# MLP of a hybrid decoder step: two blocks of 512 prompt tokens, and the 32 sample tokens as stationary tiles

## The chip, the core and the metric

The kernel runs on one core of a Trainium2 chip. TensorE (PE in the profile, PEld for its weight loads) multiplies, VectorE (DVE) and ScalarE (ACT) work element by element, GpSimd (POOL) helps them, and SyncE (SP) issues most of the DMA transfers. Matrix results land in PSUM, eight banks of 512 float32 per partition. The metric is the time of one execution on the device, in microseconds (us); less is better.

## What is computed

One inference step of a two-layer trunk over 1024 prompt tokens and 32 sample tokens (8 sequences of 4), model width 1024. Layer 0 is an mLSTM mixer, layer 1 a sliding-window attention; each is followed by the same MLP with its own weights, and the MLP is what changes:

```python
def sq_relu_mlp(x, w_up, w_down):        # w_up 1024 x 4096, w_down 4096 x 1024
    h = jax.nn.relu(x @ w_up)
    return (h * h) @ w_down
# in each layer, after the mixer:
x = x + sq_relu_mlp(rmsnorm(x, norm_ffn[l]), w_up[l], w_down[l])
```

All of it is float32. Between the two layers the residual stream is projected to the shared keys and values ("KV" below), and at the end comes a last RMSNorm.

## The kernel before

**Layout.** All 1056 tokens are columns. `x_res` holds the residual stream as 8 chunks (`k`) of 128 features by 1056 tokens. A product with a float32 weight is made of three products in the faster float32r format: `w_hi` times `x_hi`, `w_hi` times `x_lo`, `w_lo` times `x_hi`, where `hi` is a value rounded to float32r and `lo` the rest. The 1056 columns are three blocks (`TB`) of 352 (`TN`), one PSUM bank each.

**Slabs.** The weights arrive in slabs of 128 x 1024 (512 KB) in `w_raw`, which has two slots. For each slab ACT rounds `w_raw` to `w_hi` (L688), DVE subtracts to get `w_lo` (L1036), and PE multiplies. An up slab gives one group of 128 hidden features from 8 chunks; a down slab gives two groups of 128 outputs from 4 chunks each. Either way it is 8 chunk steps of nine matmuls, 72 in a slab: `chunk` goes through the three products and inside each through the three blocks of columns. SP loads slab s once `lo_split` says that slab s-2 was split.

**The MLP.** The hidden width is taken in 8 blocks (`NB`) of 512, each four up slabs and four down slabs; `walk_mlp` sets the order, with up of block f+1 ahead of down of block f, and a hardware loop of three turns around most of it. Both layers together are 128 slabs. Behind an up group, DVE scales by `rstd` (L1060), ACT takes the relu (L850), DVE squares by a multiplication (L1398), ACT rounds to `h_hi` (L852), DVE makes `h_lo` (L1400). Behind a down group DVE adds into `x_res` (L1067). Groups alternate between two sets of three banks, so PE may start a group once the group before the last was read (`out_taken`).

**Around it.** The norm's sum of squares is formed from ACT's squares (L698) of each chunk and POOL's running sum (L964), and PE adds it over the partitions during chunks 4 and 6 of the first slab behind it (L1640, L1641, L1644). Those ones-matrix products are plain float32, which the trace shows as two passes for one matmul. `x_hi` and `x_lo` of the next norm are made by `prepare` (L708, L1042), one chunk for each finished row of the last down block. The gates' small projection at the start uses the same function `slab` as the MLP.

**In the attention** the 32 sample queries are already the stationary operand once: four 32-column tiles side by side, with 128 moving columns of plain float32 (L1953). PSUM banks of the projections there follow `att_block`.

## Time and profile before

| | us |
|---|---|
| median of 3 runs | 2502.69 |
| lowest, highest | 2500.77, 2505.36 |
| the profiled execution | 2495.87 |
| its span, first to last instruction | 2496.7 |

The profiled execution is 0.3% under the median. The rows further down come from it. Its page gives the busy time of each engine, the granted clock of TensorE, the chain of work that ended last, and the costliest groups of instructions; the timeline, the stretches and the list of waits are closer views of the same trace. A row of the timeline can merge several instructions of one kind: its length then runs from the start of the first to the end of the last, and since matmuls are pipelined and each record is longer than the distance to the next, distances between starts are what counts.

### The profile page before, as it was taken

What the parts mean: (1) busy time and instruction counts of PE and PEld (TensorE: products, weight loads), DVE (VectorE), ACT (ScalarE), POOL (GpSimd) and SP (SyncE); (2) the same over time, 40 slices, a digit from 0 to 9 for tenths busy, and PEclk for the clock granted to TensorE, in tenths of its full rate; (3) what the DMA queues carried; (4) which work ended last, traced back from release to release, by engine and by line L of the source; (5) the groups of instructions that cost most, each with busy time, mean ns of one, the idle gap of its engine ahead of it and who ended that gap; (6) DMA issues with size and microseconds to landing.
All of it is one profiled execution on the core that took longest, in us unless ns stands there. A gap on an engine that the chain in (4) does not pass through costs nothing.

```text
span 2496.7 us, 36951 instructions
## 1 busy us (share of the span) xinstructions
PE 2415.8 (97%) x15530; PEld 2310.6 (93%) x15530; DVE 1172.6 (47%) x2055; ACT 655.3 (26%) x1096; POOL 162.5 (7%) x208
## 2 busy tenths in 40 slices
PE   6999999989999999999999999999999999999997
PEld 6899898878999999999999877878999999999997
DVE  6555555567433333333346675476434334334333
ACT  3233222334211111111213453353212112112113
POOL 3000000003000000000002010022000000000002
PEclk7999999999999999999999999999999999999999
DMA  3111121111111111111112311101111111111111
GB/s 107 49 44 57 47 65 38 44 36 43 43 43 51 44 43 51 44 43 51 43 43 62 94 34 41 34 18 40 46 51 43 43 51 43 43 51 43 43 51 70
DMA packets 177416, 120.55 MB, mean 48 GB/s; under 512 B 23623, under 2 KB 173044, under 8 KB 177220
## 3 DMA queue, kind: packets, MB, share of 16 engines
q1 hardware_dynamic: 177108, 118.10, 16.2%
q8 instruction: 133, 2.18, 0.4%
q14 instruction: 31, 0.25, 0.0%
q10 hardware_dynamic: 144, 0.02, 0.0%
HBM read 110.94 MB, written 12.33 MB: 49 GB/s over the span
## 4 chain that ended last, share of the span: by engine, by line
PE 73%; issue 19%; DVE 4%; POOL 2%; ACT 1%; DMA 1%; SPq 0%; POOLq 0%; ACTq 0%; DVEq 0%
PE acc L1606 59%; PE acc L1888 3%; PE acc L1890 3%; PE acc L1889 3%; PE acc L1907 2%; PE acc L1930 1%; PE acc L1918 1%; POOL small L991 1%; DVE rstd L1054 1%; DVE w_lo L1036 1%; DVE x_res L1193 0%; DMA out_y_prompt<-y_out 0%; DVE q_t L1441 0%; DVE prob L1475 0%; POOL small L989 0%
## 5 line engine op out<-in xcount | busy, mean ns | idle before, releaser
L1067 DVE TENSOR_TENSOR x_res<-x_res,acc 128x1056 f32<-128x1056 f32 x128 | 160.4, 1253 | 413.4 <-PE acc L1606 413.4
L1606 PE MATMUL acc<-x_hi,w_hi 128*128 128x352 f32 x1560 | 341.1, 327 | 13.4 <-DVE x_lo L1042 5.6
L688 ACT ACTIVATE w_hi<-w_raw 128x1024 fp32r<-128x1024 f32 x180 | 189.2, 1051 | 614.9 <-PE acc L1606 527.6
L1606 PE MATMUL acc<-x_hi,w_lo 128*128 128x352 f32 x1560 | 337.5, 324 | 0.0
L1606 PE MATMUL acc<-x_lo,w_hi 128*128 128x352 f32 x1560 | 337.4, 324 | 0.0
L1606 PE MATMUL acc<-h_hi,w_hi 128*128 128x352 f32 x1536 | 332.1, 324 | 0.0
L1606 PE MATMUL acc<-h_hi,w_lo 128*128 128x352 f32 x1536 | 331.1, 323 | 0.0
L1606 PE MATMUL acc<-h_lo,w_hi 128*128 128x352 f32 x1536 | 330.6, 323 | 0.0
L1606 PEld LDWEIGHTS acc<-x_hi,w_hi 128*128 128x128 f32 x1560 | 267.2, 190 | 16.8 <-issue 11.5
L1606 PEld LDWEIGHTS acc<-x_hi,w_lo 128*128 128x128 f32 x1560 | 268.9, 189 | 0.0
L1606 PEld LDWEIGHTS acc<-x_lo,w_hi 128*128 128x128 f32 x1560 | 266.4, 189 | 0.0
L1606 PEld LDWEIGHTS acc<-h_hi,w_lo 128*128 128x128 f32 x1536 | 263.6, 188 | 0.0
L1606 PEld LDWEIGHTS acc<-h_hi,w_hi 128*128 128x128 f32 x1536 | 261.7, 189 | 0.0
L1606 PEld LDWEIGHTS acc<-h_lo,w_hi 128*128 128x128 f32 x1536 | 260.9, 188 | 0.0
L1036 DVE TENSOR_TENSOR w_lo<-w_raw,w_hi 128x1024 fp32r<-128x1024 f32 x180 | 235.5, 1308 | 20.2 <-ACT w_hi L688 20.1
L1060 DVE TENSOR_TENSOR act_a<-acc,rstd 128x1056 f32<-128x1056 f32 x64 | 80.5, 1258 | 334.3 <-PE acc L1606 332.0
L850 ACT ACTIVATE act_b<-act_a 128x1056 f32<-128x1056 f32 x64 | 69.6, 1087 | 504.3 <-DVE act_a L1060 504.3
L1688 PE MATMUL acc<-x_hi,w_hi 128*128 128x352 f32 x576 | 195.8, 340 | 4.1 <-DVE pair L1182 2.6
L1690 PE MATMUL acc<-x_hi,w_lo 128*128 128x352 f32 x576 | 186.2, 323 | 0.0
L1689 PE MATMUL acc<-x_lo,w_hi 128*128 128x352 f32 x576 | 185.9, 323 | 0.0
L1688 PEld LDWEIGHTS acc<-x_hi,w_hi 128*128 128x128 f32 x576 | 109.0, 189 | 13.1 <-issue 4.4
L1400 DVE TENSOR_TENSOR h_lo<-act_a,h_hi 128x1056 fp32r<-128x1056 f32 x64 | 80.6, 1259 | 73.8 <-ACT h_hi L852 73.8
(265 smaller groups left out, 3085.8 us busy)
## 6 DMA issues: line engine op xcount, KB each, us to landing
w_raw<-in_w_up SPq DMA_DIRECT2D x64, 512.0 KB
w_raw<-in_w_down SPq DMA_DIRECT2D x64, 512.0 KB
w_raw<-in_w_mlstm_in SPq DMA_DIRECT2D x24, 512.0 KB
x_in<-in_x_prompt SPq DMA_DIRECT2D x8, 512.0 KB, 3.9
w_raw<-in_w_mlstm_out SPq DMA_DIRECT2D x8, 512.0 KB
w_raw<-in_w_q SPq DMA_DIRECT2D x16, 256.0 KB
w_raw<-in_w_attn_out SPq DMA_DIRECT2D x16, 256.0 KB
out_y_prompt<-y_out SPq DMA_DIRECT2D x8, 512.0 KB, 2.6
```

The lines of the kernel that those rows point to most:

```text
L688: nc.scalar.activation(w_hi[:, s.parity], w_raw[:, s.parity], ACT.Copy).then_inc(hi_split, 1)
L1036: V.tensor_tensor(w_lo[:, s.parity], w_raw[:, s.parity], w_hi[:, s.parity].bitcast(F32), ALU.subtract).then_inc(lo_split, 1)
L1060: x = V.tensor_tensor(blocks(dst), group(o), blocks(rstd[:]), ALU.mult)
L1067: V.tensor_tensor(blocks(x_res[:, k]), blocks(x_res[:, k]), group(o), ALU.add).then_inc(out_taken, 1)
L1400: V.tensor_tensor(h_lo[:, half, c], act_a[:], h_hi[:, half, c].bitcast(F32), ALU.subtract).then_inc(hl_ready, 1)
L1606: last = T.matmul(out[:, b], w[:, k, m], x[:, TN * b:TN * b + TN], start=(k == 0 and i == 0), stop=(k == k_chunks - 1 and i == 2))
L1688: T.matmul(block_of(g), hi, mh[:, span(b)], start=(kk == 0), stop=False)
L1689: T.matmul(block_of(g), hi, ml[:, span(b)], start=False, stop=False)
L1690: x = T.matmul(block_of(g), lo, mh[:, span(b)], start=False, stop=(kk == n_k - 1))
L1888: T.matmul(att_block(g), hi, mh[:, span(b)], start=(kk == 0), stop=False)
L1889: T.matmul(att_block(g), hi, ml[:, span(b)], start=False, stop=False)
L1890: x = T.matmul(att_block(g), lo, mh[:, span(b)], start=False, stop=(kk == n_k - 1))
```

## The change

The prompt and the sample tokens take separate ways through both MLPs.

- **Prompt:** the 1024 columns are two blocks of 512, a full bank each. A chunk step is six matmuls of 512 columns instead of nine of 352. `row` goes through the two blocks and inside each through the three products. A group is two banks.
- **Sample:** the 32 tokens are the stationary operand, the raw float32 weights in `w_raw` the moving one, in plain float32. In an up slab (`sample_up`) eight matmuls of 128 moving columns go to four 32-column tiles of the array, two for each tile; in a down slab (`sample_down`) four matmuls of 256 columns, one for each tile, which add up in banks 6 and 7 over the whole layer. After an up block, ACT copies the four partial sums (`s_up`), and four small matmuls with a matrix of four stacked identities (`eye4`) add the parts and turn them to features by tokens (`sample_turn`). DVE scales and squares them. At the end of a layer `sample_out` does the same with eight matmuls for the down sums.
- **The element-wise work** of a prompt group is on 1024 columns, and relu and square become one DVE instruction; ACT's relu is gone.
- **Loads:** SP waits with slab s until PE has made the sample products of slab s-2 (`s_done`), since these read `w_raw`.
- **The last down block:** the sample part of the last slab runs one slab early; rows 0 to 3 no longer trigger the preparation of the next norm, since `x_res` of the samples is final only behind row 4. ACT's preparations come after all of its splits.
- **The walk:** the first four calls stand in front of the loop, which has two turns instead of three.
- **Banks:** the KV phase takes its first six banks in the order 0, 1, 4, 5, 2, 3. The gates' projection is written out and keeps its three blocks.

The core of the diff:

```diff
-    with eng.Fori(0, (NB - 2) // 2) as i:
+    up(At(1), At(s + 4), At(o + 4), 1)
+    down(At(0), At(s + 8), At(o + 8), 0)
+    up(At(2), At(s + 12), At(o + 16), 0)
+    down(At(1), At(s + 16), At(o + 20), 1)
+    with eng.Fori(0, (NB - 4) // 2) as i:
...
-                if s.const > 1:
+                if multiplied is not None:
+                    sp.wait_ge(s_done, sample_count(multiplied).value)
+                elif s.const > 1:
                     sp.wait_ge(lo_split, (s + -1).value)
...
-                        act.wait_ge(out_taken, (o + (c + 1)).value)
-                        nc.scalar.activation(act_b[:], act_a[:], ACT.Relu).then_inc(relu_ready, 1)
+                        if c == 3:
+                            act.wait_ge(s_done, sample_count(s + 3).value)
+                            if not is_block(f + fb, 0):
+                                act.wait_ge(st_ready, (f + fb).value)
+                            nc.scalar.activation(s_up[:], acc[:, UP_BANK[layer], :], ACT.Copy).then_inc(su_taken, 1)
...
-                for i, (w, x) in enumerate(((hi, mh), (hi, ml), (lo, mh))):
-                    for b in range(TB):
-                        last = T.matmul(out[:, b], w[:, k, m], x[:, TN * b:TN * b + TN],
+                    for b in range(2):
+                        for i, (w, x) in enumerate(((hi, mh), (hi, ml), (lo, mh))):
+                            last = T.matmul(out[:, b], w[:, k, m], x[:, 512 * b:512 * b + 512],
...
+                def sample_up(f, s, c):
...
+                    weights = w_raw[:, s.parity].rearrange("p (k m) -> p k m", k=KD)
+                    for k in range(KD):
+                        tile = slice(SAMP * (k % 4), SAMP * (k % 4) + SAMP)
+                        x = T.matmul(acc[tile, UP_BANK[layer], P * c:P * c + P], x_s[:, k], weights[:, k],
+                                     start=(k < 4), stop=(k >= 4))
+                    x.then_inc(s_done, 1)
+
+                def sample_turn(f):
+
+                    pe.wait_ge(su_taken, (f + (fb + 1)).value)
...
+                    for c in range(4):
+                        x = T.matmul(acc[:, TURN_BANK[layer], SAMP * c:SAMP * c + SAMP], s_up[:, P * c:P * c + P], eye4[:],
+                                     start=True, stop=True)
+                    x.then_inc(st_ready, 1)
+
+                def sample_down(f, s, c, half):
...
+                    for k in range(4):
+                        tile = slice(SAMP * k, SAMP * k + SAMP)
+                        x = T.matmul(acc[tile, DOWN_BANK + c // 2, 256 * (c % 2):256 * (c % 2) + 256], h_s[:, half, k], weights[:, k],
+                                     start=is_block(f, 0) and c % 2 == 0, stop=is_block(f, NB - 1) and c % 2 == 1)
+                    x.then_inc(s_done, 1)
...
-                        for k in (2 * c, 2 * c + 1):
-                            if last and layer == 0:
+                        if last and c == 2:
+                            act.wait_ge(s_done, sample_count(s + 3).value)
+                            nc.scalar.activation(s_down[:, 1], acc[:, DOWN_BANK + 1, :], ACT.Copy).then_inc(sd_taken, 1)
+                    if last:
+                        for k in range(KD):
+                            if layer == 0:
                                 prepare(2, KV, k)
```

**How instructions moved.** On TensorE, from the first to the second up slab of a block in layer 0 (`x_hi`, `x_lo` are the moving columns, the last size is their number). Before:

```order
L1606 MATMUL acc<-x_hi,w_hi 128x352 x2
L1606 MATMUL acc<-x_lo,w_hi 128x352 x3
L1606 MATMUL acc<-x_hi,w_lo 128x352 x3
L1606 MATMUL acc<-x_hi,w_hi 128x352 [waits out_taken,lo_split]
L1606 MATMUL acc<-x_hi,w_hi 128x352 x2
L1606 MATMUL acc<-x_lo,w_hi 128x352 x3
```

and now, at the same place:

```order
L1679 MATMUL acc<-x_hi,w_hi 128x512
L1679 MATMUL acc<-x_lo,w_hi 128x512
L1679 MATMUL acc<-x_hi,w_lo 128x512
L1924 MATMUL acc<-w_raw,x_s 32x128 [waits lo_split]
L1924 MATMUL acc<-w_raw,x_s 32x128 x7
L1679 MATMUL acc<-x_hi,w_hi 128x512 [waits out_taken]
L1679 MATMUL acc<-x_lo,w_hi 128x512
L1679 MATMUL acc<-x_hi,w_lo 128x512
L1679 MATMUL acc<-x_hi,w_hi 128x512
```

Between two slabs stand eight matmuls of 32 x 128 on `w_raw`, where before the next slab followed at once, and a slab's own matmuls are 48 of 512 columns where they were 72 of 352.

On TensorE, where an up block ends and a down block begins, in layer 0 (`h_hi`, `h_lo` are the hidden values). Before:

```order
L1606 MATMUL acc<-x_lo,w_hi 128x352 x3
L1606 MATMUL acc<-x_hi,w_lo 128x352 x3
L1613 REGISTER_ALU
L1596 REGISTER_ALU [waits lo_split]
L1852 ISA [waits out_taken]
L1606 MATMUL acc<-h_hi,w_hi 128x352 [waits hl_ready]
L1606 MATMUL acc<-h_hi,w_hi 128x352 x2
L1606 MATMUL acc<-h_lo,w_hi 128x352 x3
L1606 MATMUL acc<-h_hi,w_lo 128x352 x3
```

and now:

```order
L1679 MATMUL acc<-x_hi,w_hi 128x512
L1679 MATMUL acc<-x_lo,w_hi 128x512
L1679 MATMUL acc<-x_hi,w_lo 128x512
L1934 MATMUL acc<-eye,s_up 128x32 [waits st_taken,su_taken]
L1934 MATMUL acc<-eye,s_up 128x32 x3
L1947 MATMUL acc<-w_raw,h_s 32x256 [waits hs_ready,ssum_taken,lo_split]
L1947 MATMUL acc<-w_raw,h_s 32x256 x3
L1679 MATMUL acc<-h_hi,w_hi 128x512 [waits hl_ready,out_taken]
L1679 MATMUL acc<-h_lo,w_hi 128x512
L1679 MATMUL acc<-h_hi,w_lo 128x512
```

The four small matmuls on `s_up` and four of 32 x 256 on `w_raw` stand between the two blocks.

On ScalarE, at the end of layer 0's MLP and ahead of the KV phase (`w_hi` are splits of slabs, `x_hi` and the squares in `act_a`, `act_b` the preparation of the next norm). Before:

```order
L688 ACTIVATE w_hi<-w_raw 128x1024 [waits out_ready,w_loaded0]
L708 ACTIVATE x_hi<-x_res,gains 128x1056 [waits x_final]
L698 ACTIVATE act_a<-x_res 128x1056 [waits chunk_summed,x_final]
L708 ACTIVATE x_hi<-x_res,gains 128x1056 [waits x_final]
L698 ACTIVATE act_b<-x_res 128x1056 [waits ssq_ready,x_final]
L688 ACTIVATE w_hi<-w_raw 128x1024 [waits out_ready,w_loaded1]
L708 ACTIVATE x_hi<-x_res,gains 128x1056 [waits x_final]
L698 ACTIVATE act_a<-x_res 128x1056 [waits chunk_summed,x_final]
```

and now:

```order
L726 ACTIVATE w_hi<-w_raw 128x1024 [waits out_ready,w_loaded0]
L902 ACTIVATE s_down<-acc 128x512 [waits s_done]
L726 ACTIVATE w_hi<-w_raw 128x1024 [waits out_ready,w_loaded1]
L746 ACTIVATE x_hi<-x_res,gains 128x1056 [waits x_final]
L736 ACTIVATE act_a<-x_res 128x1056 [waits chunk_summed,x_final]
L746 ACTIVATE x_hi<-x_res,gains 128x1056 [waits x_final]
L736 ACTIVATE act_b<-x_res 128x1056 [waits ssq_ready,x_final]
L746 ACTIVATE x_hi<-x_res,gains 128x1056 [waits x_final]
```

The preparations stood between the splits, and now all eight stand behind the split for the first KV slab.

## Rows read from the trace of the kernel before

**Rows 1.** The page: busy us, share of the span and instructions of each engine.

```profile
PE 2415.8 (97%) x15530; PEld 2310.6 (93%) x15530; DVE 1172.6 (47%) x2055; ACT 655.3 (26%) x1096; POOL 162.5 (7%) x208
```

**Rows 2.** The page: the chain that ended last, share of the span by line.

```profile
PE acc L1606 59%; PE acc L1888 3%; PE acc L1890 3%; PE acc L1889 3%; PE acc L1907 2%; PE acc L1930 1%; PE acc L1918 1%; POOL small L991 1%; DVE rstd L1054 1%; DVE w_lo L1036 1%; DVE x_res L1193 0%; DMA out_y_prompt<-y_out 0%; DVE q_t L1441 0%; DVE prob L1475 0%; POOL small L989 0%
```

**Rows 3.** Page: groups, xcount | busy us, mean ns | idle before, releaser.

```profile
L1606 PE MATMUL acc<-x_hi,w_hi 128*128 128x352 f32 x1560 | 341.1, 327 | 13.4 <-DVE x_lo L1042 5.6
L688 ACT ACTIVATE w_hi<-w_raw 128x1024 fp32r<-128x1024 f32 x180 | 189.2, 1051 | 614.9 <-PE acc L1606 527.6
...
L1036 DVE TENSOR_TENSOR w_lo<-w_raw,w_hi 128x1024 fp32r<-128x1024 f32 x180 | 235.5, 1308 | 20.2 <-ACT w_hi L688 20.1
...
L850 ACT ACTIVATE act_b<-act_a 128x1056 f32<-128x1056 f32 x64 | 69.6, 1087 | 504.3 <-DVE act_a L1060 504.3
```

**Rows 4.** Timeline, MLP steady: start us, us, engine, line, operation, count.

```profile
1000.04 0.65 PE L1606 MATMUL acc<-h_lo,w_hi 128*128 128x352 f32 x3
...
1010.24 0.64 PE L1606 MATMUL acc<-h_lo,w_hi 128*128 128x352 f32 x3
```

**Rows 5.** Timeline, from a full-width matmul of 352 to one of 64 rows.

```profile
472.23 0.32 PE L1690 MATMUL acc<-x_hi,w_lo 128*128 128x352 f32 x1
472.49 0.30 PEld L1729 LDWEIGHTS acc<-pair 64*128 64x128 f32 x4 [0.22 <-issue]
```

**Rows 6.** Timeline, TensorE, four full-fp32 passes of 512 columns among those of 352.

```profile
45.10 1.02 PE L1640 MATMUL acc<-rstd,ones 128*128 128x512 f32 x2
45.96 1.02 PE L1641 MATMUL acc<-rstd,ones 128*128 128x512 f32 x2
...
47.30 0.49 PE L1606 MATMUL acc<-x_lo,w_hi 128*128 128x352 f32 x2
```

**Rows 7.** Timeline, TensorE at the half clock.

```profile
37.28 1.08 PE L1606 MATMUL acc<-x_lo,w_hi 128*128 128x352 f32 x3
38.16 0.79 PE L1606 MATMUL acc<-x_hi,w_lo 128*128 128x352 f32 x2
```

**Rows 8.** Stretches: busy (count) by engine, granted clock, DMA share, GB/s.

```profile
613.00:616.00 3.00, 3.00 (x13) 3.00 (x12) 1.82 (x2) 1.08 (x1) 0.00 (x0) 0.50 0.59 172
640.00:660.00 20.00, 20.00 (x125) 20.00 (x125) 8.57 (x7) 5.21 (x6) 0.00 (x0) 1.00 0.18 54
```

**Rows 9.** Timeline, sample queries in the attention: four 128x32 tiles side by side.

```profile
1490.34 0.43 PE L1953 MATMUL acc<-kp_t,q_m 128*32 128x128 f32 x8
...
1490.58 0.24 PE L1956 MATMUL acc<-k_t,q_m 128*32 128x32 f32 x8
...
1490.75 0.30 PEld L1907 LDWEIGHTS acc<-k_t,q_t 64*128 64x128 f32 x4
...
1491.39 0.19 PEld L1888 LDWEIGHTS acc<-x_hi,w_hi 128*128 128x128 f32 x1 [0.33 <-issue]
...
1491.65 0.32 PE L1889 MATMUL acc<-x_lo,w_hi 128*128 128x352 f32 x1
```

**Rows 10.** DMA issues: line, engine, count, KB each, median us from issue to landing.

```profile
c_old<-in_state_C SPq DMA_DIRECT2D x4, 512.0 KB, 6.2
```

**Rows 11.** The chain in order of time, behind the last matmul of layer 1's MLP.

```profile
2471.22 1.26 DVE x_res L1067
...
2476.90 1.85 PE acc L2027 x18
```

**Rows 12.** Who waited for whom (us in total, times, longest), TensorE.

```profile
PE acc L1606 <- DVE w_lo L1036: 4.5, 2, 2.3
PE acc L1606 <- issue: 3.2, 4, 1.1
```

**Rows 13.** Timeline, ACT and POOL in the last rows of layer 0's MLP.

```profile
1312.13 1.18 ACT L708 ACTIVATE x_hi<-x_res,gains 128x1056 fp32r<-128x1056 f32 x1 [4.16 <-DVE marks L1031]
...
1313.22 1.07 ACT L698 ACTIVATE act_a<-x_res 128x1056 f32<-128x1056 f32 x1
...
1314.43 2.56 POOL L964 TENSOR_TENSOR rstd<-rstd,act_a 128x1056 f32<-128x1056 f32 x1 [4.69 <-ACT act_a L698]
```

232 lines of the change are left out of this document (159 added, 73 removed).

## The prediction

> **What bounds the kernel now.** I read the page's busy times first: TensorE is busy 97% of the span, DVE 47%, ACT 26% [rows 1]. The chain of waits agrees: 59% of the span is the MLP's and the gates' matmul line [rows 2]. Then I asked whether another engine holds PE up. The list of waits gives line 1606 only 4.5 us behind `w_lo` and 3.2 us of its own issue at the loop's edges [rows 12]. For each slab DVE has about 5 us of work and ACT at most 3.2, both under a slab's 11.65. So in the MLP the time is the number of TensorE instructions times the distance between their starts. That distance comes from the timeline: from 1000.04 to 1010.24 lie 21 groups of three, so 0.1619 us for a matmul of 352 columns [rows 4]. At the full clock of 2.4 GHz 352 columns would take 0.1467; 0.0152 us come on top of each. At the half clock 1.2 GHz three take 0.88 us (37.28 to 38.16), 0.2933 each, which is 352 columns and nothing more [rows 7]. The extra belongs to the full clock.
>
> **Prompt matmuls.** Removed: nine of 352 in each of 128 x 8 = 1024 chunk steps, 9 x 0.1619 = 1.457 us a step. Added: six of 512. No float32r matmul of 512 columns is in the trace, so I bound it. From below: four full-fp32 passes of 512 columns and three of 352 lie between 45.10 and 47.30, so a pass takes (2.20 - 0.486) / 4 = 0.4285, two cycles a column and 0.002 us more [rows 6]. Half the columns' time with the same 0.002 gives 0.215. From above: if the extra grows with the columns, 0.1619 x 512 / 352 = 0.2355. Between them: a fixed extra of 0.0152 gives 0.2285. Is the extra perhaps a weight load that doesn't hide, and so gone behind a longer matmul? Before a change of the array's shape the next weight load begins 0.26 us after the start of the last 352-column matmul [rows 5], so nothing loads beside that matmul; from such a change behind a 128-column pass I find about 0.10 of emptying (below), which leaves 0.16 for the 352 columns, the same as in the stream. The extra sits in the streaming itself. I take the fixed 0.2285: a step is then 1.371, the gain 0.086 x 1024 = 88 us. At 0.2355 it is 0.044 x 1024 = 45 us, at 0.215 it is 0.167 x 1024 = 171 us.
>
> In the Trainium skill, "TensorE: Matmul & The Clock Gate", section "Wait — 56ns, not 53.3ns?", matmuls back to back are N / 2.4 ns plus about 2.5 apart. For 352 that is 0.149, where this trace shows 0.162, so the trace does not agree; for 512 it would be 0.2158, the gain 166 us instead of 88.
>
> **Sample matmuls.** The attention has the same shape, four 32-column tiles with 128 moving columns of full fp32. All eight records start before 1490.58, 0.24 us after the first [rows 9]; one after another they would need 8 x 0.107 = 0.86, with 0.107 a quarter of the 512-column pass. So four tiles run side by side and the group costs two passes, 0.21, and 0.03 for the small weight load. An up slab has two such groups (0.43), a down slab one with twice the columns (0.43). Around it the array changes its shape. Going in: 0.26 instead of 0.16 to the next load, +0.10 [rows 5], and the 0.03. Coming out: the 32-column group starts at 1490.58, takes some 0.07, and the next load comes at 1490.75, +0.10; then a full-width load before the first matmul: 1491.39 to the second matmul's start at 1491.65 is 0.26, one load of 0.10 and one matmul [rows 9]. Together 0.43 + 0.10 + 0.03 + 0.10 + 0.10 = 0.76 us a slab, and nothing hides it, since PE is the bound. 128 slabs: 97 us. The turns: 16 times four full-width matmuls of 32 columns, eight passes, and twice eight matmuls at the layers' ends, 160 passes in all. The nearest row is 18 passes of one column in 1.85 us, 0.103 each, bound by the weight load [rows 11]: 17 us. Bounds: without the changes of shape the 97 would be 59; with each twice as dear, 128.
>
> In the Trainium skill, "TensorE: Matmul & The Clock Gate", section "Measured speedup vs the span model", three column tiles gained 2.38 times, 0.79 a tile, not 3. This trace shows four at nearly full gain. By the page's share 0.43 would be 0.54, which adds 14 us: 2547.
>
> **DVE and ACT.** The relu on ACT (1.09 us, [rows 3]) goes, the copy of `s_up` and the small sample steps on DVE come: all beside PE, nothing. Only in the first block of each layer the chain root, scale, relu, square, round, split of the slab after next is late: PE waits 2.3 us for `w_lo` there, twice [rows 12], and then runs at half clock, 0.50 from 613 to 616, against 1.00 in the stream [rows 8]. The 3 us hold ten matmuls at 0.293 instead of 0.162, so this costs 1.3 us. The chain loses the relu hop, 1.1 us. The half-clock stretch may go or stay: 1.1 to 2.4 each, I take 2 each, -4 us.
>
> **The loop** has one edge a layer instead of two: of 3.2 us in four waits [rows 12] half goes, -1.6 us.
>
> **Loads.** A slab is now asked for when PE has begun slab s-2, and ACT splits it when PE begins slab s-1, some 10 us later. The slowest 512 KB transfer on the page took 6.2 us to land [rows 10]. Nothing. On SP only later loads are queued behind this wait.
>
> **The end of layer 0.** Here a wait comes in. ACT makes `x_hi` and the square of a chunk in 1.09 + 1.07 us, and POOL adds a square in 2.57 [rows 13]. Before, these ran chunk by chunk beside 5.8 us rows, so only chunk 7 was left at the end T of the last row. Now they stand behind ACT's split for the first KV slab, which waits until two rows before T: they begin at T - 10. The first two squares are there at T - 5.7, and then POOL's seven sums follow almost without a gap, with ACT's squares waiting for the sum that frees their buffer: the last ends near T + 13.4. PE needs it behind four chunks of KV, T + 5.8. It idles about 7.5 us, and as in the first block a stretch at half clock follows, 1.3. +9 us. DVE's `x_lo` for chunk 7 comes at about T + 9, before PE's T + 10. In layer 1 no split is in front; the sums end near T + 6 instead of T + 5.2 and the transposes hide most of it: +0.3. Bounds for both: 2 and 14.
>
> **Sum** against the span of 2496.7: -88 + 97 + 17 - 4 - 1.6 + 9.3 = +30, so 2526.7. The median of the runs is 6 us over the span, so 2533.
>
> **The rivals.**
> - *The extra grows with the columns.* 0.2355 a matmul: the gain is 45 instead of 88, so +73: 2575. For it: the extra is in the streaming, and at the half clock there is none, which fits a supply of columns that doesn't quite keep up. Against: the trace has one width, so either reading fits.
> - *The extra vanishes with 512 columns*, the rival on the other side. At 0.215 the gain is 171: -53, so 2450. Everything else adds 118 us, 0.115 a step, so it decides at (1.457 - 0.115) / 6 = 0.2237 us a matmul. For it: in the full-fp32 passes the extra is only 0.002. It could also be part of the way, if whole banks and other addresses stream more smoothly. Against: rows 5, where nothing else loads. By the rule of the Trainium skill, "TensorE: Matmul & The Clock Gate", named above, the sum would be -48, 2455.
> - *The tiles don't run side by side* on `w_raw`, since eight matmuls share four tiles: 1.71 instead of 0.43 in a slab, +164 us: 2697. Against: rows 9 have the same shape and show the overlap.
> - *The change doesn't do what it says*: the order shows 48 matmuls a slab and the sample's beside them, so only a wait on SP or ACT that turns up in every slab could swamp it; PE has about 10 us of slack there.
>
> **How the numbers follow.** Fixed extra 0.42; growing extra 0.27; vanishing or mostly so 0.26; serial tiles 0.03; else 0.02. A measurement tells about 0.2%, 5 us, from no change. The border of the first and third case, 0.2227 to 0.2246 us a matmul, gives "same" 0.07. Of the third case 0.21 lies below it, and 0.01 of the rest: faster 0.22. Slower 0.71. The range goes from 2458, near the low case, to 2585, the growing extra with a dearer change of shape; about 0.1 is left out on either side.
>
> **What would show it.** In the profile after: the distance of float32r matmuls of 512 columns, 0.2285 if right, 0.2355 or 0.215 for the rivals; the border is 0.2237. A gap of about 0.76 us between the last 512-column matmul of a slab and the first of the next, with eight or four tile matmuls inside it whose records nearly coincide in fours. PE's wait for POOL's `rstd` early in the KV phase near 7 us, and the granted clock at 0.50 behind it. The wait for `w_lo` in the first block shorter than 2.3 us. The prediction is wrong if the stream's distance is off by 0.005, which is 31 us, or if a wait for loads stands in every slab.

## The result and the profile after

The changed kernel takes **2548.21 us** (median of 4 runs, 2545.33 to 2549.99) where the kernel before, on the same chip, takes 2502.34 (2500.77 to 2505.36): a ratio of 1.0181, 95% interval 1.0163 to 1.0198. The forecast was slower by 30 us; it is slower by 46. The profiled execution of after has a span of 2546.5 us, that of before 2496.7.

Page of after, busy by engine and chain by line (before: [rows 1, 2]):

```profile
PE 2460.4 (97%) x14154; PEld 2023.4 (79%) x14154; DVE 1181.2 (46%) x2097; ACT 592.6 (23%) x1050; POOL 166.3 (7%) x208
...
PE acc L1679 54%; PE acc L2026 3%; PE acc L2028 3%; PE acc L2027 3%; POOL rstd L1009 1%; PE acc L2045 1%; PE acc L1947 1%; PE acc L1924 1%; PE acc L2068 1%; PE acc L2056 1%; POOL small L1036 1%; DVE rstd L1099 1%; DVE w_lo L1081 1%; PE acc L1934 1%; DVE x_res L1231 0%
```

TensorE is still the bound, 97% busy. The prompt's line is 54% of the chain instead of 59%, but the sample's three lines (1947, 1924, 1934) have come in, and a POOL line stands high.

The timeline of TensorE in an MLP of after, steady state (start us, us, engine, line, operation, count), the rows that answer to [rows 4]: a down slab, from its second matmul behind a group of sample tiles to the next group, then a place where an up slab begins.

```profile
1001.09 0.40 PE L1679 MATMUL acc<-h_lo,w_hi 128*128 128x512 f32 x1
...
1011.69 0.40 PE L1679 MATMUL acc<-h_hi,w_lo 128*128 128x512 f32 x1
1012.02 0.64 PE L1947 MATMUL acc<-w_raw,h_s 128*32 128x256 f32 x8
1012.59 0.50 PE L1679 MATMUL acc<-h_hi,w_hi 128*128 128x512 f32 x1
1012.92 0.40 PE L1679 MATMUL acc<-h_lo,w_hi 128*128 128x512 f32 x1
...
1023.52 0.40 PE L1679 MATMUL acc<-h_hi,w_lo 128*128 128x512 f32 x1
1023.85 0.64 PE L1924 MATMUL acc<-w_raw,x_s 128*32 128x128 f32 x16
1024.42 0.50 PE L1679 MATMUL acc<-x_hi,w_hi 128*128 128x512 f32 x1
1024.76 0.39 PE L1679 MATMUL acc<-x_lo,w_hi 128*128 128x512 f32 x1
```

Two readings. From 1001.09 to 1011.69 lie 46 distances, 0.2304 us each; the mean of 2656 distances between 640 and 1330 us is 0.2305. And from the last 512-column matmul before a tile group to the second behind it, 1011.69 to 1012.92, are 1.23 us where two distances would be 0.46: the group costs 0.77 (0.774 in the middle of the up slabs, 0.770 of the down slabs). (The counts of four-tile matmuls, 8 and 16, are those of the records: a full-fp32 matmul has two.)

Who waited for whom in after, TensorE, us in total, times, longest (before: [rows 12]):

```profile
PE acc L1702 <- POOL rstd L1009: 8.4, 2, 7.4
...
PE acc L2026 <- DVE x_lo L1087: 2.8, 2, 1.7
...
PE acc L1924 <- DVE w_lo L1081: 0.9, 2, 0.5
```

The wait for POOL at the end of layer 0 is there with the size that was forecast. The first block's wait for `w_lo` has shrunk from twice 2.3 to at most 0.5, and the issue waits of the MLP line are gone.

Where the 50 us between the two profiled spans lie. The borders are the starts of each layer's first MLP matmul, the start of the first KV matmul, and the end of layer 1's last MLP matmul:

| stretch | before | after | difference | forecast |
|---|---|---|---|---|
| start to MLP of layer 0 | 584.0 | 590.2 | +6.2 | 0 |
| MLP of layer 0 | 754.2 | 768.8 | +14.6 | |
| KV phase and attention | 378.9 | 389.9 | +11.0 | +9 |
| MLP of layer 1 | 754.0 | 767.7 | +13.7 | |
| the end | 25.6 | 29.8 | +4.2 | +0.3 |

The two MLPs were forecast at +20 together (-88 + 97 + 17 - 4 - 1.6) and are +28.

The first line is not the change's. A kernel that is the same as before up to this point, before_fused (below), starts its first MLP 6.7 us later than before, and up_twice (below), which is the same as after up to this point, starts it at 584.1, as early as before. First MLP matmul of after, of before_fused and of before:

```profile
590.25 0.39 PE L1679 MATMUL acc<-x_hi,w_hi 128*128 128x512 f32 x1
```

```profile
590.75 0.64 PE L1604 MATMUL acc<-x_hi,w_hi 128*128 128x352 f32 x3
```

```profile
584.01 0.64 PE L1606 MATMUL acc<-x_hi,w_hi 128*128 128x352 f32 x3
```

Over the profiled kernels of this study it lies between 584 and 592, whatever the kernel. The time at the half clock in this part differs too, 40.9 us in before, 44.3 in after and 51.1 in before_fused, but that is not all of it: h_stride_1072 (below) has 40.9 as well and starts at 588.7. Without this line the profiles differ by 43.5 us, close to the 46 of the medians.

### The profile page after: what moved, and what is told of

Its sections match the earlier page's. It is cut to its first block, busy times and chain, and to the rows that moved or that the text cites. A ratio compares the mean times of both kernels' runs of the same rounds, so it can differ in the third digit from the quotient of the medians.

```text
span 2546.5 us, 33894 instructions
## 1 busy us (share of the span) xinstructions
PE 2460.4 (97%) x14154; PEld 2023.4 (79%) x14154; DVE 1181.2 (46%) x2097; ACT 592.6 (23%) x1050; POOL 166.3 (7%) x208
## 4 chain that ended last, share of the span: by engine, by line
PE 71%; issue 19%; DVE 4%; POOL 4%; ACT 1%; DMA 1%; SPq 0%; POOLq 0%; ACTq 0%; DVEq 0%
PE acc L1679 54%; PE acc L2026 3%; PE acc L2028 3%; PE acc L2027 3%; POOL rstd L1009 1%; PE acc L2045 1%; PE acc L1947 1%; PE acc L1924 1%; PE acc L2068 1%; PE acc L2056 1%; POOL small L1036 1%; DVE rstd L1099 1%; DVE w_lo L1081 1%; PE acc L1934 1%; DVE x_res L1231 0%
## 5 line engine op out<-in xcount | busy, mean ns | idle before, releaser
L1679 PE MATMUL acc<-x_hi,w_hi 128*128 128x512 f32 x1024 | 409.3, 400 | 0.0
L1679 PE MATMUL acc<-h_hi,w_hi 128*128 128x512 f32 x1024 | 408.3, 399 | 0.0
L1679 PE MATMUL acc<-h_hi,w_lo 128*128 128x512 f32 x1024 | 402.9, 393 | 0.0
L1679 PE MATMUL acc<-x_hi,w_lo 128*128 128x512 f32 x1024 | 402.7, 393 | 0.0
L1679 PE MATMUL acc<-x_lo,w_hi 128*128 128x512 f32 x1024 | 401.2, 392 | 0.0
L1679 PE MATMUL acc<-h_lo,w_hi 128*128 128x512 f32 x1024 | 401.2, 392 | 0.0
L1103 DVE TENSOR_TENSOR x_res<-x_res,acc 128x1024 f32<-128x1024 f32 x128 | 156.3, 1221 | 473.6 <-PE acc L1679 473.6
L1679 PEld LDWEIGHTS acc<-h_hi,w_hi 128*128 128x128 f32 x1024 | 192.1, 188 | 65.8 <-issue 25.5
L1679 PEld LDWEIGHTS acc<-x_hi,w_lo 128*128 128x128 f32 x1024 | 192.1, 188 | 43.5
L1760 PE MATMUL acc<-x_hi,w_hi 128*128 128x352 f32 x576 | 196.3, 341 | 4.1 <-DVE pair L1220 2.7
L1762 PE MATMUL acc<-x_hi,w_lo 128*128 128x352 f32 x576 | 187.1, 325 | 0.0
L1761 PE MATMUL acc<-x_lo,w_hi 128*128 128x352 f32 x576 | 186.5, 324 | 0.0
```

Of the source, the lines that this page charges most:

```text
L1103: V.tensor_tensor(halves(x_res[:, k, 0:SEQ]), halves(x_res[:, k, 0:SEQ]), group(o), ALU.add).then_inc(out_taken, 1)
L1679: last = T.matmul(out[:, b], w[:, k, m], x[:, 512 * b:512 * b + 512], start=(k == 0 and i == 0), stop=(k == k_chunks - 1 and i == 2))
L1760: T.matmul(block_of(g), hi, mh[:, span(b)], start=(kk == 0), stop=False)
L1761: T.matmul(block_of(g), hi, ml[:, span(b)], start=False, stop=False)
L1762: x = T.matmul(block_of(g), lo, mh[:, span(b)], start=False, stop=(kk == n_k - 1))
```

## The experiments

The question that carried most of the forecast's range was the distance of the 512-column matmuls. It came out at 0.2305, between the forecast's 0.2285 and the rival's 0.2355. The first four kernels ask why.

Numbers 1 to 8 were run once each, and 13 runs of the kernel before on one chip lie from 2499.35 to 2507.17, so a few us in the time of a single run mean nothing. The distances and the two MLP stretches are steadier: the MLPs of after, same_weights and kv_earlier take 1536.5 us together in each of the three profiles. I go by those.

**1. Blocks of 256 columns** (label w256), the same columns in twice as many matmuls.

```diff
-                    for b in range(2):
+                    for b, c0, n0 in ((0, 0, 256), (0, 256, 256), (1, 0, 256), (1, 256, 256)):
```

> The prompt columns of the changed kernel go through TensorE in four blocks of 256 instead of two of 512; nothing else changes. The changed kernel's trace has 0.2305 us between the starts of 512-column matmuls, the kernel before 0.1619 between those of 352. If a fixed extra sits on every matmul (0.015 to 0.017 us over the columns' own time at 2.4 GHz), 256 columns are 0.107 + 0.016 = 0.123 us apart: a chunk step of twelve takes 1.476 instead of 1.383, the run is 95 us longer, about 2643 us. If the extra grows with the columns (8 to 10%), they are 0.115 to 0.117 apart, a step takes 1.39, and the run stays within 15 us of 2548. A weight load alone takes 0.103 to 0.112 in this kernel, so neither is hidden by it.

Measured: 2600.26 us. The timeline of this kernel in steady state:

```profile
999.85 0.28 PE L1679 MATMUL acc<-h_hi,w_hi 128*128 128x256 f32 x1
...
1007.94 0.28 PE L1679 MATMUL acc<-h_hi,w_lo 128*128 128x256 f32 x1
```

68 distances in 8.09 us, 0.119 each (0.1189 in the mean of 5212 at the full clock). It lies between the two theories too. From 256 to 512 columns the distance grows by 0.1116 us, 0.436 ns a column, where the full clock's own share is 0.4167; what stays is 7 ns. The same line gives 0.161 for 352 columns, where [rows 4] has 0.1619. So of the surplus of 0.017 us at 512 columns 7 ns are fixed and 10 grow with the columns. Both theories were half right.

**2. Blocks of 384 and 128** (w384_128).

```diff
-                    for b in range(2):
+                    for b, c0, n0 in ((0, 0, 384), (0, 384, 128), (1, 0, 384), (1, 384, 128)):
```

> The prompt columns go in blocks of 384, 128, 384 and 128, three products each. Two more widths for the same line: with a fixed extra, 384 columns are 0.160 + 0.016 = 0.176 us apart, and 128 columns 0.053 + 0.016 = 0.069 or, since the weight load of the next can't hide behind so short a matmul, 0.11. With an extra that grows, 384 columns are 0.174 apart and 128 again 0.11. Time if 128 takes 0.11: a step is 6 x 0.286 = 1.72 instead of 1.383, so about 2548 + 345 = 2890 us by either; the distances, not the time, tell them apart together with the run with 256.

Measured: 2887.0. Its timeline in an up slab:

```profile
1001.44 0.34 PE L1679 MATMUL acc<-x_hi,w_lo 128*128 128x384 f32 x1
1001.62 0.22 PE L1679 MATMUL acc<-x_hi,w_hi 128*128 128x128 f32 x1
1001.68 0.27 PE L1679 MATMUL acc<-x_lo,w_hi 128*128 128x128 f32 x1
...
1001.90 0.40 PE L1679 MATMUL acc<-x_hi,w_hi 128*128 128x384 f32 x1
```

The mean distance is 0.1426, so a pair takes 0.285 where the line above would give 0.238 (512 columns' worth and twice 7 ns). With 384 at 0.175 the 128 cost 0.110 in the mean: its neighbour's weights of 128 x 128 need about 0.10 us to load ([rows 11] has 0.103 for a pass of one column), and a block must be longer than that to hide it. But the three matmuls of 128 columns are not alike. The first, behind one of 384, is 0.060 from the next (1001.62 to 1001.68, 0.058 to 0.061 over 516 of them); the others take 0.111. That bears on the surplus: 128 columns are 0.053 at 2.4 GHz, so at most 7 ns come on top, where a fixed surplus of 15 ns would give at least 0.068. The line, with 0.063 for 128 and 0.175 for 384 columns, fits within 3 ns.

**3. The same weights twice running** (same_weights): blocks inside products, as in the kernel before, so that `w_hi` or `w_lo` stays for two matmuls.

```diff
-                    for b in range(2):
-                        for i, (w, x) in enumerate(((hi, mh), (hi, ml), (lo, mh))):
+                    for i, (w, x) in enumerate(((hi, mh), (hi, ml), (lo, mh))):
+                        for b in range(2):
```

> The order of the six matmuls in a chunk step: both blocks of 512 columns for one product, then the next product, so that the weights stay the same for two matmuls in a row (the kernel before did so with its three blocks). If the extra of about 0.017 us is the price of changing the weights, half of it goes for half of the matmuls: 0.008 x 6144 = about 50 us less. If it sits in the streaming of the columns, the distance stays at 0.2305 and the time within 5 us of 2548. I expect the second.

Measured: 2549.42, distance 0.2305, both as in after. The surplus isn't the change of weights. It could still be the loading: both profiles have 14154 weight loads, one for every matmul, also where the weights are the same as before. No run here takes a load away, so a part of the fixed surplus may be its own; that is open.

**4. Rows of h without the 32 sample columns** (h_stride): the changed kernel keeps 1056 columns for each chunk though a prompt matmul reads 1024.

```diff
-        h_hi = sb("h_hi", [P, 2, 4, TOK], F32R, where=phase)
-        h_lo = sb("h_lo", [P, 2, 4, TOK], F32R, where=phase)
+        h_hi = sb("h_hi", [P, 2, 4, SEQ], F32R, where=phase)
+        h_lo = sb("h_lo", [P, 2, 4, SEQ], F32R, where=phase)
```

> The hidden values are stored 1024 columns apart instead of 1056, so the moving operand of the down slabs starts at other addresses; the up slabs are as they were. In the changed kernel the distances between 512-column matmuls lie between 0.224 and 0.239 us and repeat with the address. If the address sets a part of the extra, the down slabs' mean distance moves by several ns from 0.2305 (0.005 us would be 15 us in all, either way) while the up slabs' stays. If it doesn't, both stay and the time is within 5 us of 2548.

Measured: 2539.26, 9 us less. The timeline of a down slab in this kernel:

```profile
1000.17 0.39 PE L1679 MATMUL acc<-h_hi,w_hi 128*128 128x512 f32 x1
...
1006.06 0.39 PE L1679 MATMUL acc<-h_hi,w_lo 128*128 128x512 f32 x1
```

26 distances in 5.89 us: 0.2265. In down slabs the mean is 0.2274 (after: 0.2305), in up slabs it stays at 0.2308. In after, the distances inside a slab repeat a pattern from 0.224 to 0.238 in every other chunk step; in the down slabs of h_stride 96% are 0.226 to 0.228, the first chunk step behind a tile group left out. So part of the surplus depends on where the moving operand lies in SBUF: 3072 matmuls of the down slabs by 0.0031 are 9.4 us, and the two MLPs are 8.8 us shorter.

**5. Another stride** (h_stride_1072), to see what about the place counts.

```diff
-        h_hi = sb("h_hi", [P, 2, 4, TOK], F32R, where=phase)
+        h_hi = sb("h_hi", [P, 2, 4, 1072], F32R, where=phase)
```

(and `h_lo` the same)

> The changed kernel with a row stride of h_hi and h_lo of 1072 columns (4288 bytes, 67 times 64) instead of 1056 (33 times 128) and h_stride's 1024 (16 times 256). If the start's place within 256 bytes counts, three of four chunks of a down slab now begin off it: the distance in down slabs rises from 0.2309 to about 0.233 to 0.235 us (512 rows x 6 matmuls: +6 to +12 us, 2554 to 2560). If 64 bytes are enough, it falls to 0.2274 as in h_stride: 2539. If only the length of the rows counts: unchanged at 2548.

Measured: 2552.17, and in a down slab:

```profile
1000.71 0.39 PE L1679 MATMUL acc<-h_hi,w_lo 128*128 128x512 f32 x1
...
1011.15 0.39 PE L1679 MATMUL acc<-h_hi,w_lo 128*128 128x512 f32 x1
```

45 distances in 10.44 us, 0.232. The MLPs are 4.2 us longer than in after. Slower than 1056, as a rule by the start's place says, but by less than it says (0.233 to 0.235, 2554 to 2560). "64 bytes are enough" and "only the length counts" are out. Which multiple is needed is open; before_even_h, the last kernel below, adds to it.

**The sample matmuls.** Three kernels take the 0.77 us of a slab apart.

**6. The up slab's eight tile matmuls twice** (up_twice).

```diff
-                    for k in range(KD):
+                    for k in (*range(KD), *range(KD)):
```

> The eight tile matmuls of each up slab are issued twice, the second time from the start again, so the result is the same. This adds four passes of 128 columns to each of 64 slabs and no change of shape. With four tiles truly side by side a pass is 0.107 us: +0.43 a slab, +27 us, 2575. If part of the 0.77 us grows with the number of matmuls (their issue, or tiles that hinder each other on the same bank), it is more: at 0.77 a slab +49 us.

Measured: 2571.01, +23 us (the two MLPs +29.7; the part before them was by chance 6 us shorter). The timeline at one of its up slabs:

```profile
1052.26 0.40 PE L1679 MATMUL acc<-x_hi,w_lo 128*128 128x512 f32 x1
1052.59 1.08 PE L1924 MATMUL acc<-w_raw,x_s 128*32 128x128 f32 x32
1053.60 0.50 PE L1679 MATMUL acc<-x_hi,w_hi 128*128 128x512 f32 x1
1053.93 0.39 PE L1679 MATMUL acc<-x_lo,w_hi 128*128 128x512 f32 x1
```

1052.26 to 1053.93 less two distances is 1.21 (median over the slabs 1.211), against 0.774 in after. Eight more matmuls cost 0.437: four of them side by side are 0.22, two passes of 128 columns. What is left of the 0.774, 0.337, is paid once a group, however long it is.

**7. One full-width matmul in place of the tiles** (full_width). It leaves out the samples' share of both MLPs: the tile matmuls are replaced by a single 128 x 128 one, of 128 columns in an up slab and 256 in a down slab.

```diff
-                    for k in range(KD):
-                        tile = slice(SAMP * (k % 4), SAMP * (k % 4) + SAMP)
-                        x = T.matmul(acc[tile, UP_BANK[layer], P * c:P * c + P], x_s[:, k], weights[:, k],
-                                     start=(k < 4), stop=(k >= 4))
+                    x = T.matmul(acc[:, UP_BANK[layer], P * c:P * c + P], ident[:], weights[:, 0], start=True, stop=True)
```

> The tile matmuls of each slab are replaced by one full-width float32 matmul on the same weights (128 columns in an up slab, 256 in a down slab), so the sample's part of the MLP is left out; waits, loads, copies and turns stay. A down slab streams the same two passes of 256 columns (0.43 us) as before, only without changing the array's shape; an up slab streams two passes of 128 instead of four. In the changed kernel a slab's last 512-column matmul and the first of the next are about 0.77 us further apart than in the stream. If the change of shape costs 0.33 of that, this gap becomes about 0.44 in a down slab and 0.22 in an up slab, and the time falls by 64 x 0.33 + 64 x 0.55 = 56 us, to about 2492. If the price is the streaming of raw weights and not the shape, a down slab's gap stays at 0.77 and the time falls only by the halved up part, some 25 us.

Measured: 2492.89; the two MLPs are 52.7 us shorter than in after, where 56 were expected. The timeline at one of its down slabs:

```profile
1063.58 0.39 PE L1679 MATMUL acc<-h_hi,w_lo 128*128 128x512 f32 x1
1063.81 0.59 PE L1942 MATMUL acc<-w_raw,ident 128*128 128x256 f32 x2
1064.05 0.58 PE L1679 MATMUL acc<-h_hi,w_hi 128*128 128x512 f32 x1
1064.47 0.39 PE L1679 MATMUL acc<-h_lo,w_hi 128*128 128x512 f32 x1
```

0.89 less 0.46 is 0.43: the same two passes of 256 columns that the four tiles stream, without a change of the array's shape. Against 0.77 that makes 0.34 for the change of shape, the same as up_twice gives from the other side.

**8. Tile by tile** (tile_by_tile): the two matmuls of one tile directly behind each other, so that neighbours in time share a tile in half of the cases.

```diff
-                    for k in range(KD):
+                    for k in (0, 4, 1, 5, 2, 6, 3, 7):
```

> The eight tile matmuls of an up slab go in the order of chunks 0, 4, 1, 5, 2, 6, 3, 7, so two for the same tile follow each other, instead of 0 to 7; same work, same result. If tiles run side by side only because neighbours in the queue use different ones, five rounds of two passes replace two: 5 x 0.214 = 1.07 instead of 0.43 us, +0.64 a slab, +41 us, 2589. If the queue lets later tiles pass a waiting one, nothing changes: 2548 within 5.

Measured: 2550.39. Its timeline at an up slab:

```profile
1020.82 0.40 PE L1679 MATMUL acc<-h_hi,w_lo 128*128 128x512 f32 x1
1021.14 0.67 PE L1924 MATMUL acc<-w_raw,x_s 128*32 128x128 f32 x16
1021.74 0.50 PE L1679 MATMUL acc<-x_hi,w_hi 128*128 128x512 f32 x1
1022.07 0.39 PE L1679 MATMUL acc<-x_lo,w_hi 128*128 128x512 f32 x1
```

The group costs 0.79 instead of 0.77, and the MLPs are 1.2 us longer. I had thought that a matmul on a busy tile holds up those behind it; then the group would have cost some 0.6 us more. It doesn't: the order hardly counts.

**The end of layer 0. 9. Two chunks prepared before the last split** (kv_earlier).

```diff
+                        if last and c == 3 and layer == 0:
+                            for k in range(2):
+                                prepare(2, KV, k)
...
-                        for k in range(KD):
+                        for k in range(2 - 2 * layer, KD):
```

> At the end of layer 0's MLP, ACT makes the first two chunks' preparations and squares before its split for the first KV slab instead of behind it. In the changed kernel PE waits 7.4 us for POOL's sum of squares there, and the granted clock is at a half behind it. The sums can begin some 5 us earlier, so the wait should fall to about 2.5 us and the half-clock stretch may go: 5 to 7 us less than the changed kernel, 2541 to 2543. If DVE's preparation of the last chunks is late as well, which in the changed kernel took up to 3.5 us each beside POOL, PE waits for x_lo instead and the gain is 2 us or less.

Measured: 2540.07 (2539.14 to 2540.89), a ratio to before of 1.0163 (1.0147 to 1.0180). That is 8 us less than after, but the kernel before, run beside it, was faster too, 2499.7: after is 45.9 us over its before, kv_earlier 40.4 over its own, 5.5 less. The timeline of the wait in after, and stretches around it (us, busy (count) of PE, PEld, DVE, ACT, POOL, granted clock, DMA share, GB/s):

```profile
1373.69 3.30 POOL L1009 TENSOR_TENSOR rstd<-rstd,act_b 128x1056 f32<-128x1056 f32 x1
1377.05 2.08 PE L1702 MATMUL acc<-rstd,ones 128*128 128x512 f32 x2 [7.39 <-POOL rstd L1009]
```

```profile
1373.00:1383.00 10.00, 5.95 (x13) 3.89 (x14) 7.75 (x7) 0.00 (x0) 4.28 (x3) 0.50 0.31 87
1383.00:1386.00 3.00, 3.00 (x20) 3.00 (x20) 0.93 (x2) 0.00 (x0) 0.00 (x0) 0.97 0.95 256
```

and in kv_earlier:

```profile
1369.26 1.13 PE L1705 MATMUL acc<-rstd,ones 128*128 128x512 f32 x2 [3.98 <-POOL rstd L1012]
```

TensorE waits 4.0 instead of 7.4 us (2.5 was expected), waits less for `x_lo` (1.3 instead of 2.8), and behind the wait it works 3.4 us at the half clock instead of 6, which is 1.4 less lost. The three together are 6.3 us; one more stretch of 3.4 us at the half clock, at 1687.9, takes 1.7 back. The profile has 385.1 us for the KV phase and attention instead of 389.9, 4.8 less. So the change at this place is worth about 5 us, at the low end of the 5 to 7 expected. The profiled spans differ by 9.2 us; the rest of that lies before the first MLP (2.6) and behind the last (1.7), where nothing was changed.

**10. The three prices mended together** (after_all): kv_earlier, h_stride, and the tile groups of two up slabs one behind the other.

```diff
-                        if not first:
-                            sample_up(f, s + c, c)
+                        if is_block(f, 0):
+                            if c > 0:
+                                sample_up(f, s + c, c)
+                        elif c % 2 == 1:
+                            sample_up(f, s + (c - 1), c - 1)
+                            sample_up(f, s + c, c)
```

> The changed kernel with its three mendable prices mended, the same arithmetic: the sample tiles of two up slabs run one behind the other (in all blocks but a layer's first), x_hi of the first two chunks ready before the end of layer 0, and a row stride of h_hi and h_lo of 1024 columns instead of 1056. If the prices add up: changes of shape, 28 to 32 fewer at the 0.337 us that up_twice and full_width agree on, -9.4 to -10.8 us; the wait at the end of layer 0, -8 as in kv_earlier; the stride, -9 as in h_stride: 2548.2 - 27 = 2521 us (2516 to 2526), about 0.75% above the kernel before. Rival: the pairs delay the samples' eviction, so that PE waits for acc banks or for h_s, which shows as waits of 0.5 us or more at the sample tiles: 2530 or more. In neither case does it reach the kernel before.

Measured: 2527.73 (2525.55 to 2530.93), a ratio to before of 1.0098 (1.0081 to 1.0116). Its timeline at a pair of up slabs:

```profile
1029.81 0.40 PE L1682 MATMUL acc<-x_hi,w_lo 128*128 128x512 f32 x1
1030.13 1.08 PE L1927 MATMUL acc<-w_raw,x_s 128*32 128x128 f32 x32
1031.14 0.50 PE L1682 MATMUL acc<-x_hi,w_hi 128*128 128x512 f32 x1
1031.48 0.39 PE L1682 MATMUL acc<-x_lo,w_hi 128*128 128x512 f32 x1
```

A pair costs 1.21 instead of twice 0.774: one change of shape, 0.34, is gone. The two MLPs lose 18.0 us against after, where stride and pairs were expected to bring 18.4 to 20; no new wait stands at the tiles. But the KV phase and attention lose only 1.8 us, not the expected 8 or the 4.8 of kv_earlier: POOL's wait is 4.0 as in kv_earlier, and three stretches of 3.4 us at the half clock stand in the attention and at its end (1533.9, 1554.4, 1684.1), where after has none. They come without a change at this place too: same_weights, whose instructions there are those of after, has two (1542.9 and 1549.7), and its KV phase and attention take 391.9 us instead of 389.9. So of the expected 27 us came 20.5, and chance is enough to explain the rest.

**11 and 12. The kernel before, with parts of the change.** before_fused takes only the fused relu and square.

```diff
-                        act.wait_ge(out_taken, (o + (c + 1)).value)
-                        nc.scalar.activation(act_b[:], act_a[:], ACT.Relu).then_inc(relu_ready, 1)
...
-                        dve.wait_ge(relu_ready, (h + 1).value)
-                        V.tensor_tensor(act_a[:], act_a[:], act_b[:], ALU.mult).then_inc(act_ready, 1)
+                        dve.wait_ge(out_taken, (o + (c + 1)).value)
+                        V.scalar_tensor_tensor(act_a[:], act_a[:], 0.0, act_a[:], ALU.max, ALU.mult).then_inc(act_ready, 1)
```

> The kernel before with max(x,0)*x in one VectorE instruction instead of a ScalarE relu and a VectorE product, which takes 256 ScalarE instructions of about 1 us away. PE is bound by its own stream in the MLP stages (it waits for nothing there but the first block), so my theory gives no change: 2502.3 - 1 to - 3 us, only from h being ready earlier at the first slabs of each layer. Rival: engines that are less busy beside PE leave PE's stream faster (ports or clock): then the distance of 352-column matmuls falls below 161.9 ns and the time by 0.3% or more. It is also the base for the next kernel.

Measured: 2498.34 (2494.52 to 2501.57, 8 runs), a ratio of 0.9979 (0.9969 to 0.9990): 4 us less than before's 2502.36. The distance of its 352-column matmuls is 0.1618, as before, so the rival falls. TensorE's wait in layer 0's first block; layer 1's is the same:

```profile
PE acc L1604 <- DVE w_lo L1034: 1.1, 1, 1.1
```

1.1 us instead of 2.3 in [rows 12], twice: the relu hop that the forecast took out of this chain, 2.2 us in all. The stretches at the half clock behind these waits in before (613.0 and 1746.2, 3.4 us each, 1.7 lost in each) are gone with it, and against them the waits called issue grew from 3.2 to 4.2 us. That makes 4.6, and the two MLPs are 4.3 us shorter: more than the 1 to 3 expected, by the half clock that I hadn't counted.

before_even_h adds column blocks of 384, 384 and 288 and rows of 1088 columns for h.

```diff
-        h_hi = sb("h_hi", [P, 2, 4, TOK], F32R, where=phase)
+        h_hi = sb("h_hi", [P, 2, 4, 1088], F32R, where=phase)[:, :, :, 0:TOK]
...
-                    for b in range(TB):
-                        last = T.matmul(out[:, b], w[:, k, m], x[:, TN * b:TN * b + TN],
+                    for b in range(3):
+                        n0 = (384, 384, 288)[b]
+                        last = T.matmul(out[0][:, b] if b < 2 else out[1], w[:, k, m], x[:, 384 * b:384 * b + n0],
```

> before_fused with column blocks of 384, 384 and 288 in place of three times 352, in every full-width pass, and a row stride of 1088 columns for h_hi and h_lo alone, so that every moving operand of a down slab begins at a multiple of 256 bytes (x_hi and x_lo keep 1056, so that in an up slab every other chunk begins 128 bytes off). The columns are the same, and a line with a fixed part and a slope gives the same sum per row. If where an operand begins sets the surplus (as h_stride had it: 0.2308 to 0.2274 at 512 columns, 3.5 ns of each matmul), nine matmuls of a down row give back 9 x 3.2 to 3.5 ns = 0.03 us, 512 rows 15 us: 2485 to 2490 us; up slabs keep their pace or gain a few us, since offsets of blocks no longer alternate within a row. If the effect is peculiar to the 512-column rows: no change from before_fused. If blocks of unequal length cost more (as 384 beside 128 did, bound there by the weight load): slower than before_fused.

Measured: 2497.27 (2492.87 to 2497.65), ratio 0.9972 (0.9959 to 0.9984): not to be told from before_fused. The mean distance is 0.1614 instead of 0.1618, and nine matmuls of a down slab take 1.454 us instead of 1.456, where 1.43 was expected. The starts do have an effect: in its down slabs 384 columns take 0.174 to 0.176 almost throughout, in its up slabs, where every other chunk begins 128 bytes off, 0.170 to 0.182. But the mean hardly moves (0.1751 against 0.1759). So what fell is the forecast that every matmul gives back 3 ns or more. Rows of a down slab whose starts are all multiples of 256 bytes have a surplus of 14 ns at 288 columns (0.1342), 15 at 384 and 14 at 512 (h_stride), and those with the stride of 1056 have 12 at 256, 15 at 352 and 17 at 512. By these rows such starts gain only at the widest blocks; why was not tested. These two kernels are the fastest of the study that compute everything; nothing built on the changed kernel came up to the kernel before.

## Why the prediction was right, and where it was off

It said slower, with 2533 us and a range from 2458 to 2585, which held both signs; it is 2548. The sign came out by the sum that it gave, with one term mis-sized. Step by step:

- **Prompt matmuls: right mechanism, the term mis-sized.** 0.2285 was taken, 0.2305 measured: the gain is 1024 x (1.457 - 1.383) = 76 us instead of 88. The step that failed is "I take the fixed 0.2285". The surplus has a fixed and a growing part (w256, w384_128) and a part that goes with the address (h_stride: 0.2274 without it). That a weight load isn't its cause was argued from [rows 5] and stays unproven: same_weights shows only that it isn't the change of weights. The rule of the Trainium skill, "TensorE: Matmul & The Clock Gate", section "Wait — 56ns, not 53.3ns?", gives 0.2158 at 512 columns; the measured 0.2305 doesn't agree with it.
- **Sample tiles: right.** 0.76 forecast, 0.774 and 0.770 measured, and both parts with it: 0.43 of stream (0.437 by up_twice, 0.427 by full_width) and 0.33 of change of shape (0.337, 0.343). This is the term that decides the sign: 128 x 0.77 = 99 us against a gain of 76. The share that the Trainium skill gives for three tiles, in "TensorE: Matmul & The Clock Gate", section "Measured speedup vs the span model", would have made the stream 0.54, an estimate; the trace does not agree, four tiles ran at full gain here. (The forecast's upper bound for this term has a slip: with the changes of shape twice as dear, 97 + 38 is 135, not 128. Nothing else used it.)
- **Turns:** the turn and the down tiles beside it cost 1.58 where the tiles alone cost 0.77, so 0.81 for eight passes of 0.10, 13 us for the 16 of them; the eight matmuls at each layer's end cost 1.8, so 3.6 in all. Together 17, as forecast.
- **First block and loop edges: right mechanism, too small.** 99 + 17 - 76 is +40, the MLPs are +28.3: these two places gave back 11 to 12 us, where 5.6 were forecast. The waits for `w_lo` went from 4.5 to 0.9 us, the stretches at the half clock behind them (613.0 and 1746.2) are gone in both layers, 1.7 each, and of the issue waits of the MLP line, 3.2 us, not half is gone but all. That is 10.2.
- **The end of layer 0: near in size, but by luck, since two errors cancel.** The forecast had the sums end at T + 13.4 and TensorE need them at T + 5.8. With T at 1359.0 they end at 1377.0, T + 18.0, since five of POOL's seven additions took 3.3 to 3.4 us where the row had 2.57; and TensorE got to its wait only at 1369.7, T + 10.6, since it multiplies five chunks before it needs the sums, not four (45 matmuls of 352, 7.3 us), and waits 2.8 us for DVE's `x_lo` on the way. 7.4 us of wait came out where 7.5 stood. Idle time of 7.4 and 2.8, and 3 us lost by working some 6 us at the half clock (the stretch was 10.2 us long, not 3.4), make 13; against them stand the 0.6 us that the kernel before waits here and two stretches at the half clock in its attention (1507, 1514), which after doesn't have. That comes to the measured +11.0 within 2 us. And 11.0 is the least of what was seen: over the nine profiles of kernels with this order the KV phase and attention take 389.9 to 395.9 us, 11 to 17 over before; all but after have stretches at the half clock in the attention. So the +9 was too small. kv_earlier shows that the place and the cause are right.
- **The end of the kernel: missed.** +0.3 forecast, +4.2 measured. The chain of sums was later than in before by 1.4 us, not 0.8, and behind it the transposes and the last passes ran at the half clock. The rows of after, behind the last matmul of the MLP:

```profile
2516.29 0.40 PE L1679 MATMUL acc<-h_hi,w_lo 128*128 128x512 f32 x1
...
2520.77 3.89 PE L2173 MATMUL acc<-ident,x_final_gain 128*128 128x128 f32 x17 [1.79 <-ACT x_final_gain L753]
...
2524.45 3.60 PE L2165 MATMUL acc<-ones,rstd 128*128 128x1 f32 x18
```

and of before:

```profile
2474.82 2.08 PE L2035 MATMUL acc<-ident,x_final_gain 128*128 128x128 f32 x17 [1.31 <-ACT x_final_gain L715]
...
2476.73 2.00 PE L2027 MATMUL acc<-ones,rstd 128*128 128x1 f32 x18
```

  3.89 against 2.08 and 3.60 against 2.00 is 3.4 of the 4.2 us. The clock of that stretch of after is 0.53, in before's 2475 to 2496 it is 0.87:

```profile
2519.00:2533.00 14.00, 10.22 (x49) 10.15 (x50) 2.17 (x6) 3.44 (x6) 4.11 (x2) 0.53 0.16 63
```

```profile
2475.00:2496.00 21.00, 11.45 (x83) 10.12 (x82) 7.09 (x12) 6.29 (x10) 1.26 (x1) 0.87 0.52 206
```

  The early fall comes without the change too: before_even_h, which keeps the kernel before's order of preparations and sums, also goes to the half clock early (at 2468.9, for 13.7 us), and its end takes 29.0 us, as long as in after. before_fused's takes 25.5. What makes the clock fall earlier was not tried, so how much of the 4.2 is the change's stays open.
- **Loads: right.** The new wait on SP for `s_done` never reaches TensorE.

So by the profiles, without their first line, the time is 14 us over the forecast: 12 for the distance of the 512-column matmuls and 2 for the tiles, 4 at the end and 2 at the end of layer 0; the first block and the loop edges gave some 6 back. The medians say 16. The terms' errors partly cancel.

## What to carry to other kernels

Taking a few columns out of a long matmul stream pays only if what replaces them costs less: a chunk step of six matmuls of 512 instead of nine of 352 brought 76 us in all, and four narrow tiles, side by side without loss, cost 99, 44 of them for the change of the array's shape, 0.34 us a visit, and turning their results another 17. Visit the other shape rarely, with long groups: one group for two slabs saves a whole change, the order inside it doesn't matter. A surplus of some per cent over the clock's own time of a matmul is worth a look at where the moving operand's rows begin: here 32 unused columns in the stride cost 9 us at blocks of 512, while starts at multiples of 256 bytes brought next to nothing at blocks of 384.

## What the runs showed of the hardware that I hadn't expected

- The distance of back-to-back float32r matmuls was 0.1189, 0.1618 and 0.2305 us at 256, 352 and 512 columns: about 7 ns and 0.436 ns a column. With rows that begin at multiples of 4096 bytes it was 0.227 at 512 columns, with multiples of 4224 bytes 0.2305, with 4288 bytes 0.232.
- A matmul of 128 columns behind one of 384 was 0.060 us from the next; behind another of 128 it was 0.111, with a weight load of 128 x 128 for each.
- Eight narrow matmuls on four tiles took 0.77 us in the order 0 1 2 3 0 1 2 3 and 0.79 in the order 0 0 1 1 2 2 3 3.
- POOL's additions and DVE's `x_lo` ran longer when they ran together: 2.4 to 2.6 and 1.32 us apart, up to 3.4 and 3.5 together. Two rows of after, the first with POOL idle, the second with its addition beside it:

```profile
1350.39 1.32 DVE L1087 SCALAR_TENSOR_TENSOR x_lo<-x_res,gains,x_hi 128x1056 fp32r<-128x1056 f32 x1 [0.89 <-ACT x_hi L746]
...
1360.94 3.53 DVE L1087 SCALAR_TENSOR_TENSOR x_lo<-x_res,gains,x_hi 128x1056 fp32r<-128x1056 f32 x1
```

- The same instructions before the first MLP took from 584 to 592 us in the thirteen profiles of kernels that share them, with 41 to 51 us at the half clock among them.
